# Post-norm of a macaron decoder step: the residual add of every second chunk moves from VectorE to GpSimd

**Profile.** The page is one execution under the profiler, slowest core; times in us unless marked ns, Lnnn a source line. Parts: engine busy times, 40 slices in busy tenths (PEclk is TensorE's granted clock), DMA queues, the critical chain, the costliest instruction groups (busy, mean ns, idle before and its releaser), DMA issues.

```text
span 3144.4 us, 56333 instructions
## 1 busy us (share of the span) xinstructions
PE 2903.4 (92%) x22503; PEld 2465.3 (78%) x22503; DVE 1385.3 (44%) x2546; ACT 1325.0 (42%) x1798; POOL 40.4 (1%) x74
## 2 busy tenths in 40 slices
PE   5999997999899989899998999998989889899996
PEld 3899876888778867699887899876866557789996
DVE  2444237777655554544424444332124443454433
ACT  2554335555322225555434554332123334465542
POOL 0000000000000000000000000000000000000000
PEclk8999998999899889999999999999999998999998
DMA  6223441222112214222352223431355534322221
GB/s 232 87 101 123 171 153 48 74 72 78 64 57 83 90 57 170 93 103 95 114 189 98 81 93 120 171 132 60 109 161 154 171 98 181 127 81 93 98 93 64
DMA packets 58216, 349.21 MB, mean 111 GB/s; under 512 B 7473, under 2 KB 7810, under 8 KB 28546
## 3 DMA queue, kind: packets, MB, share of 16 engines
q1 hardware_dynamic: 52274, 322.85, 29.2%
q0 software_dynamic: 5840, 24.93, 2.2%
HBM read 335.30 MB, written 12.45 MB: 111 GB/s over the span
## 4 chain that ended last, share of the span: by engine, by line
PE 84%; DVE 8%; ACT 3%; DVEq 2%; issue 2%; DMA 1%; ACTq 0%; SPq 0%; POOL 0%
PE PS L815 53%; PE PS L780 10%; PE PS L829 2%; PE PS L983 2%; PE PS L797 2%; PE PS L1206 1%; PE PS L1188 1%; PE PS L1191 1%; PE PS L1167 1%; PE PS L853 1%; PE PS L948 1%; DMA weight_ring<-in_ada_w 1%; PE PS L1198 1%; DVE arena L2093 1%; PE PS L837 1%
## 5 line engine op out<-in xcount | busy, mean ns | idle before, releaser
L1719 DVE TENSOR_TENSOR w_rest<-weight_ring,w_hi 128x1024 bf16<-128x1024 f32 (+1 forms) x304 | 363.6, 1197 | 871.6 <-ACT w_hi L1370 866.5
L1370 ACT ACTIVATE w_hi<-weight_ring 128x1024 fp32r<-128x1024 f32 (+1 forms) x304 | 315.3, 1037 | 852.5 <-PE PS L815 844.6
L815 PE MATMUL PS<-hid_hi,w_hi 128*128 128x260 f32 x2688 | 363.4, 288 | 2.1 <-ACT w_hi L1370 2.1
L815 PEld LDWEIGHTS PS<-hid_hi,w_hi 128*128 128x128 f32 x2688 | 332.6, 189 | 5.5 <-issue 3.2
L815 PE MATMUL PS<-hid_rest,w_bf 128*128 128x260 bf16 x2688 | 329.7, 275 | 0.0
L815 PE MATMUL PS<-hid_bf,w_rest 128*128 128x260 bf16 x2688 | 327.8, 274 | 0.0
L1371 ACT ACTIVATE w_bf<-weight_ring 128x1024 bf16<-128x1024 f32 (+1 forms) x304 | 309.1, 1017 | 0.0
L815 PEld LDWEIGHTS PS<-hid_bf,w_rest 128*128 128x128 bf16 x2688 | 260.4, 97 | 40.3
L815 PEld LDWEIGHTS PS<-hid_rest,w_bf 128*128 128x128 bf16 x2688 | 247.1, 97 | 43.3
L780 PE MATMUL PS<-hidden,weight_ring 128*128 128x260 f32 x896 | 206.2, 393 | 12.8 <-ACTq L524 8.9
L780 PEld LDWEIGHTS PS<-hidden,weight_ring 128*128 128x128 f32 x896 | 175.5, 197 | 42.3 <-ACTq L524 9.3
(11 more groups left out here) (400 smaller groups left out, 4157.5 us busy)
## 6 DMA issues: line engine op xcount, KB each, us to landing
weight_ring<-in_ffn_gu SPq DMA_DIRECT2D x88, 1024.0 KB, 4.8
ada_chunks<-in_ada_w SPq DMA_DIRECT2D x40, 1536.0 KB, 6.6
weight_ring<-in_ffn_wd SPq DMA_DIRECT2D x32, 1408.0 KB, 5.9
weight_ring<-in_w_hgrn SPq DMA_DIRECT2D x16, 1024.0 KB, 4.8
weight_ring<-in_ada_w SPq DMA_DIRECT2D x8, 1536.0 KB, 8.1
weight_ring<-in_w_ssm SPq DMA_DIRECT2D x8, 1536.0 KB, 6.5
weight_ring<-in_mla_pairs SPq DMA_DIRECT2D x8, 1536.0 KB, 6.5
weight_ring<-in_w_out_ab SPq DMA_DIRECT2D x8, 1024.0 KB, 8.1
```

Of the source, the lines that this page charges most:

```text
L815: last = pe.matmul(PS[:, bank + hf, 0:HT], w[:, buf, k * P:(k + 1) * P], x[:, first + k, hf * HT:(hf + 1) * HT], start=start and w is w_hi ...
L1370: act.activation(hi[:, buf, 0:n], src, ACT.Copy).then_inc(w_hi_ready, 1)
L1719: tt(WL_[:, buf, 0:n], W[:, slot, j * DC * P:j * DC * P + n], WH[:, buf, 0:n].bitcast(F32), ALU.subtract).then_inc(w_rest_ready, 1)
```

**Starting point.**

| | before |
|---|---|
| median of 3 runs (lowest to highest) | 3149.97 us (3140.21 to 3153.35) |
| profiled execution, its own time | 3146.2 us |
| profiled span | 3144.4 us |
| busy: PE | 2903.4 us (92%) |
| busy: DVE | 1385.3 us (44%) |
| busy: ACT | 1325.0 us (42%) |
| busy: POOL | 40.4 us (1%), 74 instructions |
| scaling of Y by VectorE (L1774) | 48 instructions, 746 ns each (median) |
| adding to X by VectorE (L1777) | 48 instructions, 698 ns each (median) |

**Task.**

```python
def rmsnorm(x, g):
    xf = x.astype(F32)
    r = lax.rsqrt(jnp.mean(xf * xf, axis=-1, keepdims=True) + EPS)
    return (xf * r).astype(x.dtype) * g

def gated_residual(x, y, g, gate, w):
    return x + w * gate[:, None] * rmsnorm(y, g)

# per layer, three times (mixer: MACARON_W is 1.0 instead)
h = modulate(x, P['norm_pre'][layer, 0], mod[:, 0, 0], mod[:, 0, 1])
y = swiglu(h, P['ffn_wg'][layer, 0], P['ffn_wu'][layer, 0], P['ffn_wd'][layer, 0])
x = gated_residual(x, y, P['norm_post'][layer, 0], mod[:, 0, 2], MACARON_W)
```

**Change tried.** In each post-norm VectorE scales both chunks of a pair as before, and its drain after that now counts up a new semaphore `y_scaled`. VectorE then adds the even chunk alone to X, and GpSimd, which waits on `y_scaled`, adds the odd one and counts up `x_odd`. The squares of the next pre-norm wait on `x_ready` for even chunks and on `x_odd` for odd ones. GpSimd does its adds in program order with its DMA issues: those of the first post-norm stand ahead of the loads for the first mixer, and those of the last are interleaved with the stores of X.

```diff
--- before.py
+++ after.py
@@ -384,6 +384,8 @@
         rest_ready = sem("rest_ready")
         acc_ready = sem("acc_ready")
         x_ready = sem("x_ready")
+        x_odd = sem("x_odd")
+        y_scaled = sem("y_scaled")
         w_hi_ready = sem("w_hi_ready")
         w_bf_ready = sem("w_bf_ready")
         w_rest_ready = sem("w_rest_ready")
@@ -714,7 +716,14 @@
             pool.sem_inc(st_ok, 1)
 
 
+            def post_norm(s):
+
+                for c in range(1, DC, 2):
+                    pool.wait_ge(y_scaled, (s * DC + c + 1) // 2)
+                    pool.tensor_tensor(X[:, c, :], X[:, c, :], Y[:, c, :], ALU.add).then_inc(x_odd, 1)
+
             pool.wait_ge(stage_done, 3 * FFN0_DONE)
+            post_norm(0)
             pool.dma_start(LB, A["lb_logits"]).then_inc(vec_in, 16)
             pool.dma_start(HVEC[:, 2, :], A["hg_norm"]).then_inc(vec_in, 16)
             pool.dma_start(CT2[:, :], A["mixer_const"]).then_inc(vec_in, 16)
@@ -753,6 +762,8 @@
                 pool.dma_start(O["ssm_sample"][g], SM0).then_inc(st_out, 16)
                 pool.wait_ge(st_out, g * 80 + 80)
                 pool.sem_inc(st_ok, 1)
+            for s in range(1, 4):
+                post_norm(s)
             pool.wait_ge(stage_done, 3 * FFN3_DONE)
             pool.dma_start(GQ, A["mla_gq"]).then_inc(m_cks, 16)
             pool.dma_start(GKV, A["mla_gkv"]).then_inc(m_cks, 16)
@@ -761,8 +772,12 @@
             pool.dma_start(O["ckv"], CKV).then_inc(out_stored, 16)
             pool.dma_start(O["kpe"], KPE[0:ROPE, :]).then_inc(out_stored, 16)
             pool.wait_ge(out_stored, 32 * HG + 32)
+            post_norm(4)
             for c in range(0, DC, 2):
-                pool.wait_ge(x_ready, 5 * DC + c + 2)
+                pool.wait_ge(y_scaled, (5 * DC + c + 2) // 2)
+                pool.tensor_tensor(X[:, c + 1, :], X[:, c + 1, :], Y[:, c + 1, :], ALU.add).then_inc(x_odd, 1)
+                pool.wait_ge(x_ready, (5 * DC + c) // 2 + 1)
+                pool.wait_ge(x_odd, (5 * DC + c) // 2 + 1)
                 pool.dma_start(O["y"][:, c:c + 2, :], X[:, c:c + 2, :]).then_inc(out_stored, 16)
             pool.wait_ge(out_stored, 32 * HG + 32 + 16 * (DC // 2))
 
@@ -1344,7 +1359,7 @@
                     if ffn and c in (2, 4):
                         cut_of(("up", s))(0, 0, c // 2 - 1)
                     if s:
-                        act.wait_ge(x_ready, (s - 1) * DC + c + 1)
+                        act.wait_ge(x_odd if c % 2 else x_ready, ((s - 1) * DC + c) // 2 + 1)
                     act.activation(Y[:, c, :], X[:, c, :], ACT.Square).then_inc(pre_sq, 1)
                 act.wait_ge(sums_ready, 2 * s + 1)
                 inv_rms(root_ready, D)
@@ -1772,9 +1787,8 @@
                 for c in range(0, DC, 2):
                     for cc in range(c, c + 2):
                         stt(Y[:, cc, 0:NP_], Y[:, cc, 0:NP_], GM[:, cc, 0:1], R[:, 0:NP_], ALU.mult, ALU.mult)
-                    dve.drain()
-                    for cc in range(c, c + 2):
-                        tt(X[:, cc, :], X[:, cc, :], Y[:, cc, :], ALU.add).then_inc(x_ready, 1)
+                    dve.drain().then_inc(y_scaled, 1)
+                    tt(X[:, c, :], X[:, c, :], Y[:, c, :], ALU.add).then_inc(x_ready, 1)
 
             def ffn_up(s, f):
                 def finish(i, jj):
```

**Predicted.** The prediction took VectorE's chain in six post-norms as the bound: with the engines taking turns, 0.5 us more per pair makes 2.0 us per post-norm and 12 us over six, so 3162 us, range 3143 to 3176 us.

**Effect.** New time over old: 1.0054, so slower.

| | before | changed | ratio, 95% interval |
|---|---|---|---|
| median (lowest to highest) | 3147.85 us (3140.21 to 3153.35), 8 runs | 3166.36 us (3158.16 to 3171.13), 8 runs | 1.0054 (1.0043 to 1.0064) |
| profiled execution, its span | 3146.2 us, 3144.4 us | 3166.6 us, 3164.8 us | |
| busy: POOL | 40.4 us, 74 instructions | 72.3 us, 98 instructions | |
| busy: DVE | 1385.3 us, 2546 instructions | 1395.9 us, 2522 instructions | |

The kernel became slower by 17 us as the ratio has it (3147.85 x 0.0054), 18.5 us as the medians have it. VectorE has 24 instructions less and is busy for 10.6 us longer. The next three views show why.

What follows compares the result with a forecast made beforehand.

Steps and rivals of the forecast that it cites:

- A chain on VectorE sets the pace of the post-norm, 2.71 us a pair: Post-norm: TensorE waits on VectorE's two scalings (1.41 us) and two adds (1.31 us) per pair; all six lie on the path.
- That the two engines take turns: Post-norm adds: GpSimd's and VectorE's exclude each other, held likelier; a pair takes 3.2 us, 0.5 us more than now.
- GpSimd's add at 0.7 to 1.4 us, middle 1.1: Odd-chunk add on GpSimd: estimated at one to two times VectorE's 0.70 us for the same add.
- The loss of the kernel as six times the loss on VectorE, 12 us: All six post-norms: 2.0 us lost in each, 12 us in all; 2 us to 19 us across the add's range.
- the case that was given 0.38: Whole kernel: slower by over 0.5%, chance 0.38.
- the one given 0.58: Whole kernel: time within 0.5% of before, chance 0.58.
- The loads for the first mixer: Loads GpSimd issues about 12 us later have room: last issued at 459.6 us, landed 9.9 us after, first waited for at 495.79 us.
- The way to the other side: Post-norms: engines run side by side, last odd chunk ready at 9.0 instead of 10.85 us, 1.9 us less in each of six.

**Why the prediction was right, and where its sums were short.**

**The main cause.** The change gave GpSimd every second residual add, to run beside VectorE's. The kernel became slower by 17 us (ratio 1.0054, 1.0043 to 1.0064) because GpSimd's add and VectorE's adds and scalings of two SBUF inputs hardly run side by side: the one that starts second waits for the first. VectorE's add of the even chunk went from 0.70 us to 1.83 us though it waits on no semaphore of GpSimd. With GpSimd filling a chunk instead of adding, at the same moments behind the same semaphores but without a read, VectorE's add took 0.70 us again, and the kernel 3143.06 us, 0.21% under the kernel before, instead of 3166.36 us. With an order that forbids the overlap both adds had their own lengths, 1.28 and 0.70 us, and the kernel took 3168.24 us, nearly the time of the change. Of the 16.2 us that the trace of the changed kernel shows, 13.2 us are VectorE's longer chain (2.1 to 2.2 us in each of six post-norms), and 3.0 us come from one more square of ScalarE behind the last add in five of them. In each of these collisions both engines read the sub-layer output; no run has them read different tiles, so that case stays open.

**A chain on VectorE sets the pace of the post-norm, 2.71 us a pair: right, but only just.** The prediction took the post-norm (two scalings, then two adds, four pairs of chunks) for a pure VectorE chain. It is one in the kernel before and in the changed one, where ScalarE waits for every last add. But as soon as VectorE gets faster the squares on ScalarE and their sums on TensorE take over: with the collision gone VectorE's last add ended 2.3 us earlier than before (9.1 instead of 11.4 us after the post-norm's start), and the next hidden input began only 0.1 to 1.3 us earlier.

**That the two engines take turns was held likelier than that they run side by side: right.** The Trainium skill says in "SBUF — State Buffer", section "Who interferes with whom", that a VectorE instruction with two SBUF inputs contends with a GpSimd instruction that reads SBUF, not with one that only writes it, and that the later one is blocked whole. The runs agree on the first part: 1.83 us beside GpSimd's add, 1.14 us beside its copy, 0.70 us beside its fill. On the second they agree almost: VectorE lost 1.13 us to an add of 1.28 us and 0.44 us to a copy of 0.62 us, so 0.15 to 0.18 us of the two were still overlapped.

**GpSimd's add at 0.7 to 1.4 us, middle 1.1: right as a range, low in the middle.** It measured 1.28 us. The pair came to 3.27 us instead of the forecast 3.2, and the last add 2.1 to 2.2 us later in each stretch instead of 2.0. The two small errors (0.2 us more for the add, less the 0.15 us of overlap) nearly cancel.

**The loss of the kernel as six times the loss on VectorE, 12 us: too small, the step that was mis-sized.** It left out what stands behind the last add. The prediction counted up to VectorE's last add, but the kernel feels the next hidden input, which came 2.8 us later per stretch, not 2.2. The even chunk now gets ready last, together with the odd one, so two squares of ScalarE follow the last add instead of one. With the roles of the engines exchanged (GpSimd adds the even chunk, VectorE the odd), and nothing else, that 0.56 us per stretch went away and the kernel took 3160.22 us. Five times 2.8 and once 2.2 us are 16.2 us, within the measured 14 to 20 us. The predicted 3162 us was 4 us low, inside the range of 3143 to 3176 us. It was that close partly by luck: it was counted from 3149.97 us, the median of three runs, which is 2 us above the median of all eight, so the loss itself was 5 to 6.5 us larger than forecast. The measured 0.54% fell into the case that was given 0.38 (slower by over 0.5%) and not into the one given 0.58 (within 0.5%), but the interval, 0.43 to 0.64%, reaches into both.

**The loads for the first mixer, which GpSimd issues behind its adds, have room: right, though the delay was put too small.** They were issued 16 us later, counted from the start of the post-norm, and not the forecast 12. The last landed 12.8 us before it was waited for, and their first user began 19.60 us after the hidden input in both kernels.

**The way to the other side, 3139 us if the engines ran side by side: the mechanism did not occur, and its price was too good.** It credited each of six stretches with 1.9 us. (It put the old chain at 10.85 us; the rows give 472.58 - 461.66 = 10.92 us, which changes nothing.) With GpSimd's add replaced by one fill without a read, which does not collide, the six gave 5.7 us by the trace, and the kernel was 6.6 us faster than before (3143.06 us, ratio 0.9979). ScalarE's squares and TensorE's sums kept the rest.

**What to carry to other kernels.**

In this kernel GpSimd was no second VectorE for adds whose operands lie in SBUF: the pair counted nearly as one engine, with the moved add at GpSimd's length (1.28 us against 0.70 us). Beside a fill, which reads no SBUF, VectorE's add kept its 0.70 us. Moving work off the engine that sets a chain's pace is worth only the distance to the next engine in that chain; here, with the fill in place of the add, it was 3.5 us over five stretches in place of the 11 us that VectorE saved in them. And where a consumer takes pieces in order, the piece that gets ready last should be its last one, and be alone: two pieces ready at once put one more piece of the consumer's work at the end.

**What the runs showed that was not expected.**

- The loss of VectorE is not quite GpSimd's duration. It lost 1.13 us to an add of 1.28 us and 0.44 us to a copy of 0.62 us. Its add starts at most 30 ns after GpSimd's instruction, and ends 0.55 to 0.56 us behind it, beside the add and the copy alike, where alone it needs 0.70 us.
- GpSimd's copy of one 128x520 f32 chunk took 0.62 us and its fill 0.53 us, its add of two inputs 1.28 us: twice the copy, and 1.8 times VectorE's add.
- A fill on GpSimd does hold up a short VectorE instruction with one input. In the kernel with two fills in place of each add of GpSimd, two small scalings of tables (72 elements per partition) started beside the last fill of the third post-norm, and took 0.58 and 0.52 us in place of 0.18 us. The Trainium skill, "SBUF — State Buffer", section "Who interferes with whom", says that such an instruction can run in a mode that takes both ports and then contends with GpSimd; the rows fit that, and no row shows the mode.

```profile
1724.51 0.53 POOL L725 MEMSET sub_out<- 128x520 f32 x1
1724.51 0.58 DVE L1748 TENSOR_SCALAR pre_scale<-modulation 128x72 f32<-128x72 f32 x1
1724.61 0.52 DVE L1749 TENSOR_SCALAR post_scale<-modulation 128x72 f32<-128x72 f32 x1
```

- A drain on GpSimd's queue behind a DMA issue was dear. With a drain between two fills GpSimd stood for 5.13 us once in the second post-norm, 0.55 us once in the fifth and 2.0 us three times in the last, each time at the first drain after a DMA issue of its own; with the drain and the second fill left out none of these stalls was there. In the last post-norm most of the 6 us came back: from the last store's issue to the end of the span it was 3.4 us (3145.1 - 3141.68) instead of 9.1 us. What the drain waits for was not tried.
